# Twelve slots in place of nine in the ring of raw weights of a streaming encoder layer

## The chip, the cores and the metric

The kernel runs on all eight NeuronCores of one Trainium2 chip as eight independent programs with the same instructions and different data. The time is the device time in microseconds (us) of the slowest core, and the median of several runs is taken. In the profile each core has a span of its own, from its first to its last instruction; the time of a run lies a little above the longest span.

## The reference

One inference step of one hybrid layer, for a prompt of 512 frames and eight sampled streams of 16 frames. Cut to what matters:

```python
xn = rms_norm(x, p['norm_mix_pre'])
z = xn @ p['w_in']                       # (1024 x 11288): queries, keys, values, gates of three mixers
fq, fk, fv, ff, lx, lg, gq, gk, gv, glr, gog, mg = jnp.split(z, _split_points(), axis=-1)
...   # forgetting attention (8 heads), RG-LRU with a short convolution, gated linear attention (4 heads)
proj = jnp.einsum('btnc,ncd->btnd', branches, p['w_branch'])    # 3 x 1024 x 1024
mix = jnp.sum(gates * proj, axis=2) @ p['w_out']                # 1024 x 1024
x = x + rms_norm(mix, p['norm_mix_post'])
hn = rms_norm(x, p['norm_mlp_pre'])
u = jnp.square(jax.nn.relu(hn @ p['w_up'])) @ p['w_down']       # 1024 x 4096, 4096 x 1024
x = x + rms_norm(u, p['norm_mlp_post'])
```

Everything is float32, and the weights are used once: each core reads all of them, about 96 MB.

## The kernel before

Each core owns 80 frames and computes keys, values and states of the history before them as well. A weight matrix is cut into **units** of 128 partitions by 1024 floats (512 KB); there are 184 of them, numbered in the order of use in the list `UNITS`. A unit passes through three engines:

- SP issues the load of the raw unit into a slot of the ring `w_raw` (`unit`, L359 to L361).
- ScalarE (ACT) rounds it to the matmul's format into one of five slots of `w_hi` (`hi_after`, L853). It waits for the landing, and for TensorE to be done with the unit five before.
- VectorE (DVE) writes the rounding error over the raw unit in place (`w_lo`, L1210). TensorE then multiplies activations, also split in two parts, with both: three passes a unit. When it is done with a unit it raises `pe_unit`.

A unit that serves only the 80 own frames takes six matmuls of 512 columns (L513); one of a key or an LRU channel block (L527) and one of the values (L537) also serve the history and take several times as long.

The ring has nine slots. SP's instructions stand in one order, that of the units, and SP stops at the first load whose slot is not free. Slots and waits come from a small table that is made ahead of the program:

```python
TAIL0 = XN_LAST + NRAW
for u_ in range(NU):
    turn_ = (u_ - TAIL0) % (NRAW + NTAIL)
    added_ = u_ >= TAIL0 and turn_ < NTAIL
    SLOT.append(NRAW + turn_ if added_ else (u_ if u_ < TAIL0 else TAIL0 + turn_ - NTAIL) % NRAW)
    ...
    FREED_BY.append(before_[-1] if before_ else XN_LAST if added_ else None)
...
def unit(u):
    if FREED_BY[u] is not None:
        sp.wait_ge(pe_unit, FREED_BY[u] + 1)
    sp.dma_start(raw_of(u), wu_d[u]).then_inc(raw_in[SLOT[u]], 16)
```

Up to unit 100 (`XN_LAST`, the last that reads the normalized input) a unit thus waits for the unit nine before it. After unit 100 the memory of the normalized input is dead, and eight more slots (`w_raw_tail`) join: from there on the ring has seventeen. What follows unit 100 is called the tail here: three units of the second branch, the third branch (104 to 111), the output projection (112 to 119), the up projection (120 to 151) and the down projection (152 to 183). In it every unit takes six matmuls.

Two places matter below. In the first 60 us, units 10 to 13 are the first half of the queries (`q`, 0), 14 and 15 the first values, 16 to 19 the second half of the queries. ACT's order there is: round units 15, 16 and 17, then scale the first queries out of PSUM (L876), then round unit 18. TensorE transposes these queries (L550) after the first of four blocks of the values. In the tail, after the output projection, ACT rounds unit 121, squares the first half of the result (L1136), rounds unit 122, squares the second half (L1140) and takes the root; DVE then forms the residual sum (L1624), and TensorE transposes it (L812) and starts the up projection.

POOL (GpSimd) issues the loads of caches, gates and residuals and the stores of the states on a queue of its own.

Of the kernel before, what the change touches and what calls it, by code (L numbers as in the profile page):

```python
# [71 lines left out]
NU = len(UNITS)  # L72
AT_UNIT = {u: i for i, u in enumerate(UNITS)}

NRAW = 9
NTAIL = 8
NSP = 5
NZ = 3
# [23 lines left out]
XN_LAST = AT_UNIT[("gv", GLA_H - 1, 1)]  # L102
TAIL0 = XN_LAST + NRAW
SLOT, NTH, FREED_BY = [], [], []
# [4 lines that stand above are left out]
    NTH.append(SLOT.count(SLOT[-1]))  # L109
# [18 lines left out]
def build(nc):  # L128
# [34 lines left out]
    with ExitStack() as ctx:  # L163
        def sb(name, shape, dt=F32):
            return ctx.enter_context(nc.sbuf_tensor(name, shape, dt))

        def sems(names):
            return [ctx.enter_context(nc.semaphore(n)) for n in names.split()]
# [24 lines left out]
        WH = sb("w_hi", [P, NSP, D], F32R)  # L193
        with nc.sbuf_tensor("w_lo", [P, NRAW, D], F32R) as WL:
            pass
        raw = sb("w_raw", [P, NRAW, D])
        GE = sb("gates", [OWN, 3, D])
# [73 lines left out]

        raw_in = sems(" ".join(f"raw_in{i}" for i in range(NRAW)))

# [1540 lines left out]
```

## Time and profile before

| what | us |
|---|---|
| time, median of 3 runs (540.91 to 542.66) | 541.07 |
| time of the profiled execution | 539.91 |
| longest span in it (core 2) | 538.1 |
| shortest span in it (core 1) | 532.8 |
| TensorE busy on core 2 | 504.5 (94%) |
| VectorE busy | 399.9 (74%) |
| ScalarE busy | 340.8 (63%) |
| loads of `w_raw`, median from issue to landing | 6.8 |
| loads of `w_raw_tail`, median from issue to landing | 18.5 |

The times of engines are sums over the span. A busy TensorE is modelled from pipelined matmuls, so a short loss shows as a larger distance between two matmul starts rather than as idle time. In the page's row of forty slices (13.45 us each) the DMA engines are full in slice 2, go down to 0.2 in between, and are full from slice 31 to slice 39.

### The profile page before, as it was taken

What the parts mean: (1) busy time and instruction counts of PE and PEld (TensorE: products, weight loads), DVE (VectorE), ACT (ScalarE), POOL (GpSimd) and SP (SyncE); (2) the same over time, 40 slices, a digit from 0 to 9 for tenths busy, and PEclk for the clock granted to TensorE, in tenths of its full rate; (3) what the DMA queues carried; (4) which work ended last, traced back from release to release, by engine and by line L of the source; (5) the groups of instructions that cost most, each with busy time, mean ns of one, the idle gap of its engine ahead of it and who ended that gap; (6) DMA issues with size and microseconds to landing.
All of it is one profiled execution on the core that took longest, in us unless ns stands there. A gap on an engine that the chain in (4) does not pass through costs nothing.

```text
span 538.1 us, 7108 instructions; the slowest of 8 cores (532.8 to 538.1 us)
## 1 busy us (share of the span) xinstructions
PE 504.5 (94%) x2658; PEld 381.1 (71%) x2658; DVE 399.9 (74%) x570; ACT 340.8 (63%) x478; POOL 56.0 (10%) x86
## 2 busy tenths in 40 slices
PE   2599899999999999999999999999999969999995
PEld 2367777779777977787668779797796646666653
DVE  2645968777587769766977975856648989998785
ACT  5658546473658365745699684555736669887673
POOL 2423010011003000200000010000000002231000
PEclk9999999999999999999999999999999989999998
DMA  8957959433742574316853793824329999999992
GB/s 226 332 156 254 271 143 323 139 107 113 240 153 100 107 223 156 104 42 206 250 178 104 223 252 129 231 85 156 118 65 311 294 332 341 326 331 328 339 329 77
DMA packets 31030, 110.21 MB, mean 205 GB/s; under 512 B 3872, under 2 KB 4224, under 8 KB 30740
## 3 DMA queue, kind: packets, MB, share of 16 engines
q1 hardware_dynamic: 27972, 99.65, 58.1%
q0 software_dynamic: 3024, 10.10, 7.1%
q8 instruction: 21, 0.34, 0.3%
q14 instruction: 13, 0.11, 0.1%
HBM read 107.35 MB, written 2.39 MB: 204 GB/s over the span
## 4 chain that ended last, share of the span: by engine, by line
PE 61%; DVE 12%; ACT 11%; DMA 9%; issue 6%; SPq 1%; DVEq 0%; ACTq 0%
PE psum L513 26%; PE psum L527 17%; PE psum L537 9%; DMA w_raw<-in_wu 6%; ACT w_hi L853 4%; DMA w_raw_tail<-in_wu 4%; DVE w_lo L1210 2%; DVE arena_b L1339 1%; PE psum L631 1%; DVE small L1307 1%; DVE arena_a L1304 1%; PE psum L565 1%; PE psum L601 1%; PE psum L778 1%; DVE arena_b L1334 1%
## 5 line engine op out<-in xcount | busy, mean ns | idle before, releaser
L1210 DVE TENSOR_TENSOR w_lo<-w_raw,w_hi 128x1024 fp32r<-128x1024 f32 x145 | 179.6, 1271 | 43.5 <-ACT w_hi L853 33.3
L853 ACT CAST w_hi<-w_raw 128x1024 fp32r<-128x1024 f32 x140 | 143.1, 1047 | 88.2 <-PE psum L527 47.6
L527 PE MATMUL psum<-xn_hi_lo,w_hi 128*128 128x512 f32 x320 | 103.5, 404 | 11.0 <-DVE xn_hi_lo L1239 6.5
L537 PE MATMUL psum<-w_hi,xn_hi_lo 128*128 128x256 f32 x512 | 94.4, 286 | 0.4 <-DVE arena_a L1219 0.4
L537 PEld LDWEIGHTS psum<-w_hi,xn_hi_lo 128*128 128x128 f32 x512 | 80.2, 191 | 2.4 <-DVE arena_a L1219 1.6
L527 PEld LDWEIGHTS psum<-xn_hi_lo,w_hi 128*128 128x128 f32 x320 | 61.0, 192 | 28.6 <-issue 8.4
L537 PE MATMUL psum<-w_lo,xn_hi_lo 128*128 128x256 f32 x256 | 72.4, 283 | 0.0
L513 PE MATMUL psum<-w_hi,xn_hi_lo 128*80 128x512 f32 x208 | 68.2, 409 | 0.0
L527 PE MATMUL psum<-xn_hi_lo,w_lo 128*128 128x512 f32 x160 | 63.5, 397 | 0.0
L513 PE MATMUL psum<-w_hi,mix_x_hi_lo 128*80 128x512 f32 x160 | 51.5, 403 | 1.5 <-DVE w_lo L1210 0.7
L1210 DVE TENSOR_TENSOR w_lo_tail<-w_raw_tail,w_hi 128x1024 fp32r<-128x1024 f32 x39 | 49.1, 1289 | 4.1 <-ACT w_hi L853 3.7
L537 PEld LDWEIGHTS psum<-w_lo,xn_hi_lo 128*128 128x128 f32 x256 | 49.0, 191 | 0.0
L853 ACT CAST w_hi<-w_raw_tail 128x1024 fp32r<-128x1024 f32 x39 | 40.5, 1048 | 11.3 <-DMA w_raw_tail<-in_wu 8.5
L513 PEld LDWEIGHTS psum<-w_hi,xn_hi_lo 128*80 128x80 f32 x208 | 29.8, 148 | 17.0 <-issue 2.7
L513 PE MATMUL psum<-w_hi,arena_a_r 128*80 128x512 f32 x128 | 40.1, 394 | 0.7 <-DVE w_lo L1210 0.3
L513 PE MATMUL psum<-w_lo,xn_hi_lo 128*80 128x512 f32 x104 | 40.8, 392 | 0.0
L527 PEld LDWEIGHTS psum<-xn_hi_lo,w_lo 128*128 128x128 f32 x160 | 30.8, 192 | 6.5
L513 PEld LDWEIGHTS psum<-w_hi,mix_x_hi_lo 128*80 128x80 f32 x160 | 23.1, 150 | 14.0 <-issue 1.9
L513 PE MATMUL psum<-w_hi,branch_hi_lo 128*80 128x512 f32 x96 | 32.0, 415 | 0.0
L513 PEld LDWEIGHTS psum<-w_hi,arena_a_r 128*80 128x80 f32 x128 | 18.3, 148 | 12.9 <-DVE w_lo_tail L1210 2.0
L513 PEld LDWEIGHTS psum<-w_lo,xn_hi_lo 128*80 128x80 f32 x104 | 15.4, 148 | 8.5
L925 ACT ACTIVATE arena_a<-arena_a,small 80x768 f32<-80x768 f32 x8 | 7.5, 937 | 21.2 <-DVE small L1308 21.1
(273 smaller groups left out, 712.5 us busy)
## 6 DMA issues: line engine op xcount, KB each, us to landing
w_raw<-in_wu SPq DMA_DIRECT2D x145, 512.0 KB, 6.8
w_raw_tail<-in_wu SPq DMA_DIRECT2D x39, 512.0 KB, 18.5
arena_a<-in_ck POOLq DMA_DIRECT2D x4, 512.0 KB, 6.2
arena_a<-in_vp POOLq DMA_DIRECT2D x4, 512.0 KB, 7.4
arena_b<-in_xt SPq DMA_DIRECT2D x4, 432.0 KB, 8.1
lru_w<-in_wax POOLq DMA_DIRECT2D x8, 128.0 KB, 2.8
arena_a<-in_s POOLq DMA_DIRECT2D x1, 1024.0 KB, 9.9
out_gs_new<-arena_a POOLq DMA_DIRECT2D x1, 1024.0 KB, 11.8
```

Source lines behind the costliest of these rows:

```text
L513: mm = pe.matmul(out, src(2 * i + kk, x), w[:, kk * HALF:(kk + 1) * HALF], start=(i == 0 and kk == 0 and j == 0), stop=(i == parts - 1 and ...
L527: mm = pe.matmul(bank, w_[w][:, k, :], XHL[:, k, x, :], start=(i == 0), stop=(i == len(passes) - 1))
L537: mm = pe.matmul(H2[:, t * 2 * P:(t + 1) * 2 * P], XHL[:, k, x, t * P:(t + 1) * P], w(u + k // 4)[:, (k % 4) * 256:(k % 4 + 1) * 256], sta ...
L565: mm = pe.matmul(A56[0:FROWS, 0:T], w[:, k, :], XHL[:, k, x, :], start=(i == 0), stop=(i == len(passes) - 1))
L601: pe.matmul(OFOX[h % 2], VN[:, t, cols], PT[:, t * OWN:(t + 1) * OWN], start=(t == 0), stop=False)
L631: mm = pe.matmul(A56[:, i * T:(i + 1) * T], WAX[:, n % 2, i, :], XC[:, n % 2, :], start=True, stop=True)
L778: mm = pe.matmul(out[:, lo_:hi_], SST[:, i, half], GQ[:, lo_:hi_], start=False, stop=(i == NSEG - 1))
L853: act.copy(high(u), raw_of(u)).then_inc(w_hi, 1)
L925: act.activation(S[:, h % 2, :], S[:, h % 2, :], ACT.Exp, bias=so[:, at:at + 1], accum_out=so[:, at + 1:at + 2]).then_inc(p_exp, 1)
L1210: dve.tensor_tensor(low(u), raw_of(u), high(u).bitcast(F32), ALU.subtract).then_inc(w_lo, 1)
L1304: dve.scalar_tensor_tensor(out=s, in0=A56[0:OWN, 0:KEYS], scalar=DH_SCALE, in1=MASK, op0=ALU.mult, op1=ALU.add).then_inc(s_sb, 1)
L1307: st(dve.tensor_reduce(so[:, at + 2:at + 3], s, AX.X, ALU.max))
```

## The change

The constant of the ring goes from nine to twelve. Everything that depends on it is derived: three more semaphores, three more slots of 4 KB per partition, `TAIL0` (109 to 112), and the table of slots and waits. No instruction of ACT, DVE, TensorE or POOL is added, removed or moved; some of them read another slot.

```diff
-NRAW = 9
+NRAW = 12
```

On SP, the loads of raw weights, the first difference: the list of `w_raw` and `w_raw_tail` loads with their wait on `pe_unit`, before (-) and now (+).

```order
 L375 DMA ident<-in_ident 128x128
 L375 DMA fox_parts<-in_mask 80x768
+L361 DMA w_raw<-in_wu 128x1024 x3
 L361 DMA w_raw<-in_wu 128x1024 [waits pe_unit] x100
 L361 DMA w_raw_tail<-in_wu 128x1024 [waits pe_unit] x8
-L361 DMA w_raw<-in_wu 128x1024 [waits pe_unit] x9
+L361 DMA w_raw<-in_wu 128x1024 [waits pe_unit] x12
```

Three loads, those of units 9, 10 and 11, lose their wait and follow the attention mask at once. The hundred behind them, up to unit 111 in place of 108, wait for the unit twelve before in place of nine; then come the eight of the tail slots, and from there on the ring has twenty slots in place of seventeen.

On ACT, in the first 60 us, the rounding of units 15, 16 and 17 (the first three rows), then the scaling of the first queries, then unit 18; `raw_in` is the landing of a slot. Before:

```order
L853 CAST w_hi<-w_raw 128x1024 [waits pe_unit,raw_in6]
L853 CAST w_hi<-w_raw 128x1024 [waits pe_unit,raw_in7]
L853 CAST w_hi<-w_raw 128x1024 [waits pe_unit,raw_in8]
L876 ACTIVATE arena_a<-psum,rnorm_tok 80x512 [waits pe_unit]
L853 CAST w_hi<-w_raw 128x1024 [waits pe_unit,raw_in0]
```

Now:

```order
L853 CAST w_hi<-w_raw 128x1024 [waits pe_unit,raw_in3]
L853 CAST w_hi<-w_raw 128x1024 [waits pe_unit,raw_in4]
L853 CAST w_hi<-w_raw 128x1024 [waits pe_unit,raw_in5]
L876 ACTIVATE arena_a<-psum,rnorm_tok 80x512 [waits pe_unit]
L853 CAST w_hi<-w_raw 128x1024 [waits pe_unit,raw_in6]
```

The order is the same; units 15 to 17 stood in the last three of nine slots, which units 6 to 8 had left, and stand in slots 3 to 5 of twelve, which units 3 to 5 have left.

## Rows read from the trace of the kernel before

**Rows 1.** Waits of TensorE, core 2: who for whom, us in total, times, longest.
```profile
PE psum L812 <- DVE arena_b L1624: 3.2, 1, 3.2
PE psum L550 <- issue: 1.4, 1, 1.4
PE psum L513 <- DVE w_lo_tail L1210: 0.6, 2, 0.3
```

**Rows 2.** Stretches, core 2: busy us (instructions) of five engines, clock, DMA share, GB/s.
```profile
80.00:92.00 12.00, 11.98 (x76) 9.03 (x75) 10.57 (x14) 9.30 (x15) 0.00 (x0) 1.00 1.01 318
...
350.00:398.00 48.00, 47.35 (x306) 41.20 (x305) 25.66 (x49) 25.92 (x53) 0.00 (x0) 0.96 0.30 100
...
500.00:527.00 27.00, 26.27 (x110) 15.55 (x109) 21.60 (x20) 18.78 (x20) 0.00 (x0) 1.00 0.96 329
436.50:439.30 2.80, 2.73 (x7) 1.65 (x8) 2.29 (x5) 0.87 (x1) 0.00 (x0) 0.50 1.03 326
```

**Rows 3.** ACT in order of time: start, duration, instruction [idle before it <- releaser].
```profile
60.43 1.05 ACT L853 CAST w_hi<-w_raw 128x1024 fp32r<-128x1024 f32 x1 [3.40 <-DMA w_raw<-in_wu]
61.78 1.05 ACT L853 CAST w_hi<-w_raw 128x1024 fp32r<-128x1024 f32 x1 [0.30 <-DMA w_raw<-in_wu]
62.73 0.68 ACT L876 ACTIVATE arena_a<-psum,rnorm_tok 80x512 f32<-80x512 f32 x1
```

**Rows 4.** TensorE in order of time around the first transpose of queries.
```profile
59.06 0.39 PE L537 MATMUL psum<-w_hi,xn_hi_lo 128*128 128x256 f32 x2
...
61.80 0.28 PE L537 MATMUL psum<-w_lo,xn_hi_lo 128*128 128x256 f32 x1
63.51 0.47 PE L550 MATMUL psum<-ident,arena_a 80*128 80x80 f32 x4 [1.43 <-issue]
```

**Rows 5.** SP in order of time: issues of raw units (start, from first to last end).
```profile
41.41 5.79 SPq L361 DMA_DIRECT2D w_raw<-in_wu  x2
...
366.18 11.51 SPq L361 DMA_DIRECT2D w_raw<-in_wu  x5
...
384.87 1.72 SPq L361 DMA_DIRECT2D w_raw<-in_wu  x2
...
398.48 0.33 SPq L361 DMA_DIRECT2D w_raw<-in_wu  x1
```

**Rows 6.** ACT in order of time, between output and up projection.
```profile
430.24 1.05 ACT L853 CAST w_hi<-w_raw 128x1024 fp32r<-128x1024 f32 x1 [0.38 <-DMA w_raw<-in_wu]
431.19 0.58 ACT L1136 ACTIVATE gates<-psum 80x512 f32<-80x512 f32 x1
...
432.18 1.04 ACT L853 CAST w_hi<-w_raw 128x1024 fp32r<-128x1024 f32 x1 [0.31 <-DMA w_raw<-in_wu]
433.13 0.59 ACT L1140 ACTIVATE gates<-psum 80x512 f32<-80x512 f32 x1
...
435.85 0.57 ACT L1151 CAST mix_x_hi_lo<-psum 128x160 fp32r<-128x160 f32 x2 [0.78 <-PE psum L812]
```

**Rows 7.** The same wait of TensorE on core 1.
```profile
PE psum L812 <- DVE arena_b L1624: 1.9, 1, 1.9
```

**Rows 8.** The stretch behind that wait on core 1, columns as in rows 2.
```profile
431.50:434.50 3.00, 2.97 (x11) 1.99 (x12) 2.25 (x4) 0.92 (x2) 0.00 (x0) 0.56 0.93 295
```

**Rows 9.** TensorE in order of time in the down projection.
```profile
514.82 0.39 PE L513 MATMUL psum<-w_lo,arena_a_r 128*80 128x512 f32 x1
515.51 0.46 PE L513 MATMUL psum<-w_hi,arena_a_r 128*80 128x512 f32 x1 [0.30 <-DVE w_lo L1210]
...
524.71 0.40 PE L513 MATMUL psum<-w_lo_tail,arena_a_r 128*80 128x512 f32 x1
525.20 0.69 PE L513 MATMUL psum<-w_hi,arena_a_r 128*80 128x512 f32 x2
```

**Rows 10.** POOL in order of time: the store of the states.
```profile
406.49 0.60 POOL L479 DMA_DIRECT2D out_gs_new<-arena_a  x1 [82.33 <-DVE arena_a L1554]
```

**Rows 11.** DMA issues of the page: count, KB each, median us to landing.
```profile
out_gs_new<-arena_a POOLq DMA_DIRECT2D x1, 1024.0 KB, 11.8
```

## The prediction

> **What bounds the kernel now.** I read the waits of TensorE first, then the stretches, then ACT, SP and TensorE in order of time around each wait. TensorE is busy for 94% of the span (table above), so only what it loses can be won. Its waits show three places where a load may stand behind the loss: 1.4 us before the transposes of the first queries, 3.2 us before those of the residual sum, and 0.6 us in two waits for a lower half of the weights [rows 1]. A fourth does not show as idle time: late in the down projection single matmuls start too far apart [rows 9].
>
> The stretches say where a deeper ring could help at all. From 350 to 398 us the DMA engines are 0.30 busy; from 500 to 527 us they are 0.96 busy at 329 GB/s [rows 2]. A unit of 524,288 bytes takes 1.59 us at that rate. So the ring binds before 398 us (the engines have time, SP waits for a slot), and the engines bind behind it.
>
> **The change part by part.**
>
> *First queries, 62 us.* ACT sits idle for 3.40 us until a unit lands and 0.30 us for the next; these are units 16 and 17. Only then does it scale the first queries, from 62.73 to 63.41 us [rows 3]. TensorE had them ready in PSUM when it went on to the values at 59.06 us; it ends the first block of those at 62.08 (61.80 + 0.28) and waits 1.43 us until 63.51 [rows 4]. Now units 16 and 17 wait for units 4 and 5. In the run before, units 13 and 14 had these waits: they were issued at 41.41 and at 46.87 (41.41 + 5.79 less the 0.33 us of an issue) [rows 5]. Unit 17 is then issued more than 13 us before ACT rounds unit 16 today (60.43), and would have to take far longer than a full load at 1.59 us a unit explains to be late for 58 us. The scaling then starts at about 59.3, when the queries are done, and ends near 60.0, 2 us ahead of 62.08. The 1.43 us go. Next in line is the block of values itself, which TensorE works on anyway. **1.4 us**; nothing if the loads of the 40s bunch up, 1.43 at most.
>
> *Head start of the tail.* SP issued five units from 366.18 to 377.69, two from 384.87 to 386.59, and the next, unit 108, at 398.48 [rows 5]. By the new table the last of the five waits (the end of unit 96) releases unit 108, the two others units 109 and 110. All three are thus issued 12 to 21 us earlier, while the engines are 0.30 busy [rows 2]. The next ten are released together at 398.5, as ten were before. So the full stretch begins with three units fewer to move: 3 x 1.59 = 4.8 us earlier for every unit behind, once and not once a turn, as the rate stays that of the engines. What TensorE makes of it:
>
> - Output projection: one wait of 0.3 us for a lower half [rows 1] goes. **0.3 us.**
> - Residual sum: ACT rounds units 121 and 122 on landing (0.38 and 0.31 us idle), and each delays a square behind it: the second starts at 433.13 [rows 6]. With both units 4.8 us earlier the squares wait for TensorE alone. What is left of the wait of 3.2 us is bounded from two sides: nothing goes if the chain on DVE sets it, and core 1, where the loads are earlier, keeps 1.9 us [rows 7]. I take core 1's. **1.3 us**, from 0 to 1.3.
> - Down projection: a matmul that waits starts 0.69 us after the one before (514.82 to 515.51) in place of about 0.23, the last 0.49 (524.71 to 525.20) [rows 9]. There are five such pairs, which lose 1.57 us, and the matmul behind each loses about 0.07 more. **1.9 us**, from 0 to 1.9. To run dense, TensorE must have its last weights as much earlier as it is itself ahead: 1.4 + 0.3 + 1.3 + 1.9 = 4.9 us. The loads are ahead by 4.8 and by the 1.4 us by which the tail starts sooner, 6.2 in all. That is enough by a margin of 1.3 us, and this margin is the thinnest point of the sum.
>
> *All else.* Units 9 to 11 come behind everything that the start needs in SP's order, so I cost them at nothing; the first 30 us are bound by the loads ahead of them. POOL's queue keeps its order. From 80 to 92 us the engines are full [rows 2], but TensorE is busy for 11.98 of these 12.00 us on core 2; I take nothing there.
>
> Sum: 1.4 + 0.3 + 1.3 + 1.9 = 4.9 us. The profiled execution took 539.9 us with a span of 538.1: 535.0 by its own time. The median of the runs is 1.2 us higher, so 541.07 - 4.9 = **536.1, say 536.0 us**.
>
> A rule against this change: the Trainium skill, Perfetto Trace Analysis, section What "DMA-bound" means, says that a kernel bound on its DMA engines is helped by large descriptors. Taken alone, it makes more slots worth nothing in the tail, which is rival A. The row of 350 to 398 us stands against that, since there the bound is the ring.
>
> **The rivals.**
>
> *A, no gain in the tail.* The engines are full from 398 us on, on all cores at once; if the memory behind them and not a core's own engines set the rate, three units fetched early are made up for by slower ones later, and the five pairs and the wait for the residual sum stay. For it: the rate of 329 GB/s does not move over the tail. Against it: the bytes left to move are fewer by 1.6 MB on each core. Then only 1.4 and perhaps 0.3 us go: 539.5.
>
> *B, no gain at all.* The loads of the 40s and 50s bunch up behind POOL's, so that units 16 and 17 are late again, and A holds as well: 541.
>
> *C, the clock.* Behind the wait of 3.2 us the granted clock is 0.50 (the level of 1.2 GHz) for 2.8 us [rows 2]; before it TensorE stood idle. If the shorter wait keeps it at 1.00, these 2.8 us of matmuls take 1.4: 541.07 - 4.9 - 1.4 = 534.7. Against it: core 1 waits only 1.9 us and falls to 0.56 over 3 us as well [rows 8]. The Trainium skill, TensorE: Matmul & The Clock Gate, section HAM oscillation, has idle gaps bring the clock down; by that rule a short enough gap would spare it, and core 1's row says that 1.9 us is not short enough.
>
> *D, slower.* The place is ACT's wait for the store of the states ahead of L1151. POOL issues the store of 1 MB at 406.49 [rows 10], and it takes 11.8 us [rows 11], so it lands near 418.3; ACT needs it only behind the rounding that it starts at 434, and works on L1151 at 435.85 [rows 6], 1.7 us sooner after the sum. Cover: about 14 us. With SP's queue fuller the store gets a smaller share of full engines. It decides once it takes more than 26 us, over twice as long as now, and each us beyond that is lost: at three times its time, 35 us, 9 less the 4.9 won, or 545. Nothing in the rows points to such a fall; the engines were full before, too.
>
> **How the numbers follow.** Forecast 0.64 (its own range 534.9 to 537.8: from the full sum plus a part of the clock to the tail's terms halved), A 0.16, B 0.09, C 0.07, D 0.04. About 0.3% (1.6 us) is what a measurement of this kernel can tell from no change. Forecast and C are faster by more, A lies at the border and I give two thirds of it to faster: 0.64 + 0.07 + 0.11 = 0.82. Same: 0.05 + 0.09 = 0.14. Slower 0.04. The range goes from C with a little room, 533.9, to A, 539.5; B, D and a part of C are left out.
>
> **What would show it.** The wait of L550 behind the first values is gone, and ACT no longer waits for a landing near 60 us. Units 108 to 110 are issued between 375 and 386 us. The wait at L812 is near 1.9 us on core 2. No matmul pair of the down projection is more than 0.3 us apart, and ACT does not wait for landings there at the end. The prediction is wrong if the last weights land less than 4 us earlier than now, if the wait at L812 stays at 3.2, or if a later wait of ACT or DVE takes the time back between 64 and 398 us, where I count on TensorE being bound by its own work.

## The result and the profile after

| | nine slots | twelve slots |
|---|---|---|
| median of the runs, us | 540.99 (539.97 to 542.66, 4 runs) | 536.02 (535.95 to 536.93, 4 runs) |
| ratio | 1 | 0.9909, 95% interval 0.9882 to 0.9936 |
| the profiled execution, us | 539.91 | 536.93 |
| span of its slowest core (core 2 in both), us | 538.1 | 535.0 |

In some executions the cores of one die show a lower clock than the others and the time is longer; medians, ratios and intervals in this document leave these out.

Twelve slots win 5.0 us in the median. The profiled execution wins 3.0: its slowest core also loses something that the forecast did not hold, and the two profiled executions lie on different sides of their medians. The spans of the cores show which core that is (core, span, mean granted clock):

```profile
core 0: 532.9 us, clock 0.992
core 1: 532.0 us, clock 0.991
core 2: 535.0 us, clock 0.986
core 3: 531.0 us, clock 0.990
...
core 7: 531.8 us, clock 0.990
```

Core 2 stands 2 to 4 us behind all others, and it has the lowest clock of the eight. The waits of its TensorE answer to [rows 1] (who for whom, us in total, times, longest):

```profile
PE psum L812 <- DVE arena_b L1624: 1.9, 1, 1.9
PE psum L778 <- DVE arena_a L1548: 1.3, 2, 0.6
PE psum L550 <- ACT arena_a L876: 1.2, 1, 1.2
...
PE psum L513 <- DVE w_lo_tail L1210: 0.3, 1, 0.3
```

The wait of L550 with the name "issue" is gone; the one of the same line that is left here also stands in the trace of before, at another place. L812 fell from 3.2 to 1.9. One wait for a lower half is left of two.

On SP, unit 108 is issued at 375.37 us and units 109 and 110 from 386.37, where 108 alone had come at 398.48 [rows 5]; unit 111 follows at 399.69:

```profile
375.37 0.33 SPq L361 DMA_DIRECT2D w_raw<-in_wu  x1
...
386.37 1.71 SPq L361 DMA_DIRECT2D w_raw<-in_wu  x2
```

At the first queries ACT scales them at 59.45 us, where before it began at 62.73 [rows 3], and no idle time ahead of it ends with a DMA:

```profile
56.17 3.00 ACT L853 CAST w_hi<-w_raw 128x1024 fp32r<-128x1024 f32 x3
59.45 0.68 ACT L876 ACTIVATE arena_a<-psum,rnorm_tok 80x512 f32<-80x512 f32 x1 [0.28 <-PE psum L513]
60.04 1.03 ACT L853 CAST w_hi<-w_raw 128x1024 fp32r<-128x1024 f32 x1
```

Behind the output projection ACT no longer waits for a landing ahead of a square (L1136, L1140); both wait for TensorE [against rows 6]:

```profile
430.70 0.59 ACT L1136 ACTIVATE gates<-psum 80x512 f32<-80x512 f32 x1 [0.28 <-PE psum L513]
...
433.50 0.59 ACT L1140 ACTIVATE gates<-psum 80x512 f32<-80x512 f32 x1 [1.17 <-PE psum L513]
```

The stretches of core 2 answer to [rows 2] (busy us and instructions of five engines, clock, DMA share, GB/s):

```profile
350.00:398.00 48.00, 47.36 (x288) 40.55 (x287) 25.04 (x48) 23.36 (x48) 0.00 (x0) 0.89 0.33 99
372.00:376.00 4.00, 4.00 (x20) 3.05 (x19) 1.33 (x2) 1.07 (x3) 0.00 (x0) 0.66 0.42 135
376.00:380.00 4.00, 4.00 (x8) 2.07 (x8) 2.50 (x3) 2.26 (x4) 0.00 (x0) 0.50 0.46 135
380.00:384.00 4.00, 4.00 (x12) 3.15 (x11) 1.75 (x2) 3.85 (x6) 0.00 (x0) 0.56 0.00 0
...
433.00:437.00 4.00, 1.62 (x8) 0.77 (x7) 3.93 (x9) 3.13 (x7) 0.00 (x0) 1.00 0.97 302
500.00:527.00 27.00, 27.00 (x119) 17.33 (x118) 22.54 (x20) 18.39 (x20) 0.00 (x0) 1.00 0.76 267
```

Two things are to be seen. From 500 to 527 us TensorE is busy without a gap (27.00 for 26.27), with 119 matmuls in place of 110, while the DMA engines have run out of work before the end (0.76 for 0.96). And from 372 to 384 us the granted clock lies between 0.50 and 0.66, near the lower of its two levels (1.2 GHz); from 350 to 398 us its mean is 0.89, where it was 0.96. The same stretch on core 0, which waits just as long ahead of it, holds 1.00:

```profile
376.00:380.00 4.00, 4.00 (x18) 3.30 (x18) 2.31 (x3) 3.78 (x6) 0.00 (x0) 1.00 0.41 131
```

Core 0 does 18 matmuls there, core 2 does 8.

### The profile page after: what moved, and what is told of

Read it like the earlier page. It is cut to its first block, busy times and chain, and to the rows that moved or that the text cites. A ratio compares the mean times of both kernels' runs of the same rounds, so it can differ in the third digit from the quotient of the medians.

```text
span 535.0 us, 7108 instructions; the slowest of 8 cores (531.0 to 535.0 us)
## 1 busy us (share of the span) xinstructions
PE 504.5 (94%) x2658; PEld 383.0 (72%) x2658; DVE 400.1 (75%) x570; ACT 340.8 (64%) x478; POOL 55.9 (10%) x86
## 4 chain that ended last, share of the span: by engine, by line
PE 68%; DVE 14%; ACT 9%; issue 5%; DMA 2%; SPq 1%; DVEq 0%; ACTq 0%
PE psum L513 31%; PE psum L527 17%; PE psum L537 11%; ACT w_hi L853 4%; DVE w_lo L1210 2%; DMA w_raw<-in_wu 2%; DVE w_lo_tail L1210 2%; DVE arena_b L1339 1%; PE psum L631 1%; DVE small L1307 1%; DVE arena_a L1304 1%; PE psum L565 1%; PE psum L601 1%; PE psum L550 1%; PE psum L778 1%
## 5 line engine op out<-in xcount | busy, mean ns | idle before, releaser
L1210 DVE TENSOR_TENSOR w_lo<-w_raw,w_hi 128x1024 fp32r<-128x1024 f32 x152 | 188.7, 1275 | 41.6 <-ACT w_hi L853 29.5
L853 ACT CAST w_hi<-w_raw 128x1024 fp32r<-128x1024 f32 x147 | 149.9, 1047 | 79.1 <-PE psum L527 47.3
L527 PE MATMUL psum<-xn_hi_lo,w_hi 128*128 128x512 f32 x320 | 104.5, 408 | 12.7 <-DVE xn_hi_lo L1239 7.1
L537 PE MATMUL psum<-w_hi,xn_hi_lo 128*128 128x256 f32 x512 | 94.2, 286 | 0.0
L527 PEld LDWEIGHTS psum<-xn_hi_lo,w_hi 128*128 128x128 f32 x320 | 61.6, 194 | 31.3 <-issue 10.3
L537 PEld LDWEIGHTS psum<-w_hi,xn_hi_lo 128*128 128x128 f32 x512 | 80.3, 191 | 1.3 <-DVE arena_a L1219 0.2
L537 PE MATMUL psum<-w_lo,xn_hi_lo 128*128 128x256 f32 x256 | 72.4, 283 | 0.0
L527 PE MATMUL psum<-xn_hi_lo,w_lo 128*128 128x512 f32 x160 | 63.8, 399 | 0.0
L537 PEld LDWEIGHTS psum<-w_lo,xn_hi_lo 128*128 128x128 f32 x256 | 49.0, 192 | 0.0
L1210 DVE TENSOR_TENSOR w_lo_tail<-w_raw_tail,w_hi 128x1024 fp32r<-128x1024 f32 x32 | 40.1, 1295 | 1.2 <-ACT w_hi L853 1.1
L853 ACT CAST w_hi<-w_raw_tail 128x1024 fp32r<-128x1024 f32 x32 | 33.6, 1049 | 7.7 <-PE psum L513 6.0
L527 PEld LDWEIGHTS psum<-xn_hi_lo,w_lo 128*128 128x128 f32 x160 | 31.0, 194 | 6.5
```

What stands on the lines that cost most here:

```text
L527: mm = pe.matmul(bank, w_[w][:, k, :], XHL[:, k, x, :], start=(i == 0), stop=(i == len(passes) - 1))
L537: mm = pe.matmul(H2[:, t * 2 * P:(t + 1) * 2 * P], XHL[:, k, x, t * P:(t + 1) * P], w(u + k // 4)[:, (k % 4) * 256:(k % 4 + 1) * 256], sta ...
L853: act.copy(high(u), raw_of(u)).then_inc(w_hi, 1)
L1210: dve.tensor_tensor(low(u), raw_of(u), high(u).bitcast(F32), ALU.subtract).then_inc(w_lo, 1)
```

## The experiments

Two questions were open. Does the tail gain from the three units fetched early, as the forecast had it, or from the depth of the ring within the tail? And what brings the clock down at 372 us?

In the tables below, the medians are those of one call, whose kernels ran side by side. "Late pairs" are neighbouring matmuls behind 455 us that start more than 0.12 us further apart than their kind does; the number is what they lose together, as a mean over the eight cores of the trace. "Last weights" is the landing of unit 182, also a mean over the cores. Both come from one trace of each kernel.

### Twelve slots without the head start, and the head start alone

```diff
 # no_head_start
-                if FREED_BY[u] is not None:
-                    sp.wait_ge(pe_unit, FREED_BY[u] + 1)
+                freed = FREED_BY[u]
+                if 108 <= u <= 110:
+                    freed = XN_LAST
+                if freed is not None:
+                    sp.wait_ge(pe_unit, freed + 1)
 # head_start_only has in its place
+                if 9 <= u < 108:
+                    freed = u - 9
```

> Twelve slots, but units 108 to 110 still wait for the end of unit 100, as they did with nine; every other unit waits as twelve slots let it. Theory (the head start of three units pays the tail): the first queries keep their 1.4 us, but units 108 to 110 are issued near 397 us, the last unit lands only some 1.4 to 2 us earlier than with nine slots, about five late pairs of matmuls stay in the down projection and the wait of L812 goes back toward 3.2 us on core 2: 541.0 - 1.4 = 539.5 us. Rival (the depth of the ring inside the tail pays, by covering late landings; the head start is beside the point): 536.0 us as with twelve slots, no late pairs.

> Twelve slots, but units 9 to 107 wait for the unit nine before them, as with nine slots; only from unit 108 on may a unit use the slots added. Theory (two gains that add): the landing wait of ACT near 60 us and the 1.4 us wait of L550 are back on the even cores, and the tail keeps what it gains: 536.0 + 1.4 = 537.4 us, or a little more where the thin margin of the down projection, now short of nothing (its loads start 1.4 us later and so does TensorE), opens a pair. Rival (the extra slots early on do nothing that lasts; time won at 62 us is lost again before the end): 536.0 us.

Both first ran on another chip, where TensorE lost clock on every core: 0.91 on core 4 from 447 to 480 us, 3 us of work, and 0.81 on cores 0 and 1, 6 us. The first row is that stretch of no_head_start, the second the same stretch of the later run of the same kernel:

```profile
447.00:480.00 33.00, 33.00 (x152) 21.70 (x151) 31.48 (x29) 27.50 (x34) 8.73 (x6) 0.91 1.00 329
```

```profile
447.00:480.00 33.00, 33.00 (x160) 21.41 (x159) 32.90 (x30) 28.37 (x36) 9.70 (x6) 1.00 1.00 323
```

At about the same rate of the DMA engines (329 and 323 GB/s) TensorE does 8 matmuls fewer. The late pairs were gone from seven of eight cores even without the head start, as I read it because the slower TensorE gave the loads time. The medians (542.69 and 544.03, nine slots beside them 544.17) tell nothing. Only what lies before 447 us can be read: without the head start L812 waited 2.8 to 3.4 us on three of cores 4 to 7, with the head start alone 1.9 on all. So both kernels ran once more, with ten and twelve slots beside them.

> The kernel of no_head_start once more, since TensorE had lost 3 us of clock between 447 and 480 us on every core there, which gave the loads time. Theory (the head start of three units pays the tail): where the clock is 1.00 from 447 to 480 us, the last unit lands 1 to 2 us earlier than with nine slots at most, two to five late pairs of matmuls (1 to 2 us) stay in the down projection, and the wait of L812 is above 1.9 us on some cores; 539.5 us or 3.5 more than the kernel of twelve slots beside it. Rival (the ring's depth within the tail pays): no late pairs, equal to twelve slots.

> The kernel of head_start_only once more, for the same reason. Theory: ACT waits for the landing of units 16 and 17 near 60 us again and TensorE 1.4 us at L550 on the even cores; the wait of L812 is 1.9 us on all; as TensorE and the loads both come 1.4 us later into the tail than with twelve slots, the down projection is as dense as there: 537.4 us, or 1.4 more than the kernel of twelve slots beside it. Rival (the first gain does not last): equal to twelve slots.

> Twelve slots, unchanged, beside the three others: 536 to 538 us; no or one late pair on most cores, no landing wait near 60 us, and on one to four cores a granted clock down to 0.5 between 372 and 384 us.

| same call | median, us | ratio to nine slots (95%) | wait of L812 | late pairs | last weights |
|---|---|---|---|---|---|
| nine slots (trace of before) | 543.49 | 1 | 1.9 to 3.4 | 1.58 us | 524.1 |
| twelve, no head start | 541.68 | 0.9965 (0.9941 to 0.9988) | 1.9 to 3.0 | 2.18 us | 525.3 |
| head start alone | 539.43 | 0.9942 (0.9919 to 0.9966) | 1.9 | 0.38 us | 522.3 |
| twelve slots | 536.69 | 0.9894 (0.9871 to 0.9917) | 1.9 | 0.39 us | 520.7 |

The row of nine slots has its median from this call, the rest from its trace. Without the head start the tail is as it was. These are waits and matmuls of core 4 of that kernel, whose lines are moved by three (L815 is L812):

```profile
PE psum L815 <- DVE arena_b L1627: 2.6, 1, 2.6
```

```profile
428.31 1.05 ACT L856 CAST w_hi<-w_raw 128x1024 fp32r<-128x1024 f32 x1 [1.39 <-DMA w_raw<-in_wu]
...
431.44 1.05 ACT L856 CAST w_hi<-w_raw 128x1024 fp32r<-128x1024 f32 x1 [0.24 <-DMA w_raw<-in_wu]
...
519.18 0.40 PE L516 MATMUL psum<-w_lo_tail,arena_a_r 128*80 128x512 f32 x1
520.11 0.70 PE L516 MATMUL psum<-w_hi,arena_a_r 128*80 128x512 f32 x2 [0.53 <-DVE w_lo_tail L1213]
```

ACT waits for landings ahead of the square again, and the pair at 520.11 is 0.93 us apart. The ring is as deep as with twelve slots; three units are missing from the time before 398 us, and that decides. The rival falls. The kernel takes 5.0 us more than twelve slots, where 3.5 were expected. Its first queries still gain 1.4 us, so TensorE comes earlier there; the last weights do not (525.3 against 524.1), and the late pairs are 0.6 us more, one trace against one. Against nine slots the median wins 1.8.

The head start alone keeps the tail's gain and gives 4.1 us of the 6.8 that twelve slots give in this call: 2.7 short, where 1.4 were expected. It does so although unit 108 is issued only at 384 to 389 us (374 to 376 with twelve slots), since unit 107 ahead of it in SP's order waits as with nine: what counts is that three units are in before 398 us. Of its first queries the trace says more than was expected. Unit 17 landed before 61 us on seven cores, and those lost 0.2 us there at most. Core 7 shows the whole wait (L553 is L550, L879 is L876):

```profile
59.47 1.05 ACT L856 CAST w_hi<-w_raw 128x1024 fp32r<-128x1024 f32 x1 [2.06 <-DMA w_raw<-in_wu]
62.19 1.05 ACT L856 CAST w_hi<-w_raw 128x1024 fp32r<-128x1024 f32 x1 [1.68 <-DMA w_raw<-in_wu]
63.14 0.68 ACT L879 ACTIVATE arena_a<-psum,rnorm_tok 80x512 f32<-80x512 f32 x1
...
63.92 0.47 PE L553 MATMUL psum<-ident,arena_a 80*128 80x80 f32 x4 [1.46 <-issue]
```

Its span is 537.0 us, the longest of the eight. So the 1.4 us are not lost on the even cores as such, but on whichever core gets unit 17 behind 61 us, and here that core sets the time. The next core took 536.1, so this wait explains at most 0.9 of the 2.7 us. The rest is not shown; in this trace the clock also fell near 375 us on six of eight cores, where it did so on two in that of twelve slots beside it. The two parts give 1.8 + 4.1 = 5.9 of 6.8 us; by their intervals they may well add up to the whole.

### Eleven and ten slots

The edit is `NRAW = 11` and `NRAW = 10`.

> Eleven slots. Theory (each slot added is one unit less in the full stretch, 1.59 us, until TensorE is dense): 3.2 us of head start; with the 1.4 us of the first queries the loads are 4.6 us ahead where 4.9 are wanted: 536.0 + 0.3 = 536.3, at most 537 us, with one or two late pairs at the end of the down projection. Rival (a threshold: the third slot is what lets units 108 to 110 past the end of unit 100): near 539.5 us, as with no head start.

> Ten slots. Theory: 1.6 us of head start and 1.4 us of the first queries (if one slot is enough for those) put the loads 3.0 us ahead of 4.9: 536.0 + 1.9 = 537.9 us, up to 539, with several late pairs left in the down projection. Rival (a threshold): 539.5 to 541 us.

> Ten slots once more. Theory (1.59 us of the tail for each slot until TensorE is dense): the wait of L812 at 1.9 us on most cores, one to four late pairs (0.5 to 1.5 us) in the down projection, 537.9 to 539 us, or 2 to 3 more than twelve slots beside it. Rival (a threshold at the third slot): as no_head_start_b.

Eleven and ten slots first ran in the call with the clock loss; their times (542.92 and 544.16, from one and two executions) tell no more than the others there. The waits before 447 us do: with both, L812 waited 1.9 us on cores 4 to 7, so one unit fetched early is already enough for the residual sum there. The second run of ten slots took 540.72 us, ratio 0.9957 (0.9937 to 0.9978). Expected were 2 to 3 us more than twelve slots; it was 4.0. L812 waited 1.9 us on five cores and 2.2 to 2.4 on three, but the late pairs were 2.36 us, as many as without any head start, and the last weights came at 524.2. From core 2:

```profile
519.46 0.40 PE L513 MATMUL psum<-w_lo,arena_a_r 128*80 128x512 f32 x1
520.76 0.68 PE L513 MATMUL psum<-w_hi,arena_a_r 128*80 128x512 f32 x2 [0.90 <-DVE w_lo L1210]
```

The gain for each slot is thus not the even 1.59 us that was expected of the time. My reading, which no run isolates, is that a unit fetched early is first spent on the residual sum and on the time by which TensorE itself comes earlier, and only what is left reaches the down projection. A threshold at the third slot is out for the residual sum, which is mostly mended by the first. For the down projection it is open: in time and in late pairs ten slots are as twelve without the head start (0.9957 and 0.9965, 2.36 and 2.18 us), as the rival had it, and how eleven do where the clock holds was not measured.

### The clock at 372 us

In head 2 of the gated linear attention TensorE waits 0.64 us at L778 for DVE, on every core, with nine slots and with twelve. On core 2 of the kernel with twelve slots the clock falls 1.6 us behind it (TensorE in order of time):

```profile
371.74 0.39 PE L778 MATMUL psum<-arena_a 128*128 128x16 f32 x2 [0.64 <-DVE arena_a L1548]
...
373.43 0.63 PE L513 MATMUL psum<-w_lo,branch_hi_lo 128*80 128x512 f32 x1
```

A matmul of this shape takes 0.40 us at full clock (at 519.46 in the rows above) and 0.63 here. The edit puts work into that wait:

```diff
+                if h == 3:
+                    head_square(2)
                 # ... gates of head 3
                 fills(fill[2])
+                if h == 2:
+                    fills(fill[3])
                 pe.wait_ge(at_sb, h + 1)
                 # ... output matmuls, L774 and L778
-                fills(fill[3])
-                head_square(h)
+                if h != 2:
+                    fills(fill[3])
+                    head_square(h)
```

> The kernel with twelve slots once more, unchanged, beside the two that follow: 536.0 us, with the slowest core about 2.7 us behind the other seven and a granted clock of about 0.5 there between 372 and 384 us.

> Twelve slots, and on TensorE in head 2 of the gated linear attention the block of unit 96 is put ahead of the output matmuls (L774 and L778), and the square of head 2 behind the gates of head 3, so that TensorE has work while VectorE makes what L778 waits for. Theory (the wait of 0.6 to 0.8 us at L778 brings the clock down on one or two cores, and that core sets the time): no core falls to 0.5 between 372 and 384 us, the slowest core's span comes down to that of the others, near 532: about 533.5 us. Rival (the clock falls whatever the order is, or the small matmuls around L764 to L778 bring it down): one or two cores still fall, 536.0 us.

> Nine slots with the same change of order in head 2. Theory (the clock falls there with nine slots too, on a core that is late anyway): the profiled kernel with nine slots lost only 1.4 us there on its slowest core, so 539.5 to 540.5 us. Rival (the order is beside the point): 541.0 us.

> Twelve slots with the changed order in head 2 once more, to see whether its gain and its clock hold. Theory (the wait of L778 brings the long falls of the clock): again no core stands at 0.5 for longer than about 4 us between 370 and 386 us, where 5 of 24 cores did so in the three traces of twelve slots in the old order; ratio to nine slots near 0.987, below the 0.990 of twelve slots alone. Rival (the falls come by chance, and the first trace happened to have none of the long ones): one or two cores stand at 0.5 for 6 us or more, ratio near 0.990.

| | median, us | ratio to nine slots (95%) | cores with a fall at 370 to 386 us | of these 6 us or more at 0.5 |
|---|---|---|---|---|
| twelve slots, three traces | 537.77 in the first call | 0.9904 (0.9886 to 0.9923) | 8 of 24 | 5 |
| twelve, new order | 535.72 in the same call | 0.9871 (0.9849 to 0.9892) | 3 of 8 | 0 |
| twelve, new order, again | 536.48 (nine slots beside it 543.18) | 0.9864 (0.9824 to 0.9904) | 4 of 8 | 0 |
| nine slots, new order | 541.60 in the first call (nine slots beside it 543.10) | 0.9979 (0.9963 to 0.9996) | 5 of 8 | 0 |

Twelve slots unchanged took 1.8 us more than the 536.0 expected, with four cores fallen where one was expected. The first rows are core 1 of that trace, the second core 3 with the new order, the worst of each:

```profile
372.00:376.00 4.00, 4.00 (x12) 2.61 (x12) 0.89 (x2) 1.54 (x3) 0.00 (x0) 0.55 0.32 80
376.00:380.00 4.00, 4.00 (x9) 2.39 (x8) 2.00 (x3) 2.78 (x4) 0.00 (x0) 0.50 0.29 118
380.00:384.00 4.00, 4.00 (x13) 3.14 (x13) 2.25 (x6) 3.29 (x8) 0.00 (x0) 0.67 0.00 0
```

```profile
372.00:376.00 4.00, 4.00 (x26) 3.12 (x24) 3.16 (x6) 1.49 (x4) 0.00 (x0) 1.00 0.60 190
376.00:380.00 4.00, 4.00 (x13) 2.97 (x12) 2.51 (x3) 3.92 (x6) 0.00 (x0) 0.59 0.30 117
380.00:384.00 4.00, 4.00 (x18) 3.27 (x18) 2.25 (x6) 3.29 (x8) 0.00 (x0) 0.98 0.00 0
```

The clock lost is (1 - clock) x 4 us, summed: 5.1 us on the one, 1.7 on the other. The wait of L778 in head 2 is gone, and with it the long falls; falls as such are not. So the expectation that no core falls was wrong, and in its absolute time the rival came nearer (536.0 expected, 535.72 measured, where the theory said 533.5). But twelve slots in the old order took 537.77 beside it and not 536, so the new order gives 2.0 of the 2.5 us that the theory had for it, and no long fall came. Over the seven traces of the old order with the clock at 1.00 from 447 to 480 us there are 21 falls on 56 cores, 14 of them long; over the three of the new order 12 falls on 24 cores, none long. The two intervals of the time overlap between 0.9886 and 0.9892, so the time alone would leave a doubt.

Nor is all of the time the clock's. From the first matmul of the keys (L527) of head 2 to that of head 3, core 0, whose clock held in both, takes 30.76 us in the old order (the first two rows, 345.26 to 376.02) and 29.86 in the new (the last two):

```profile
345.26 0.73 PE L527 MATMUL psum<-xn_hi_lo,w_hi 128*128 128x512 f32 x2
...
376.02 0.73 PE L527 MATMUL psum<-xn_hi_lo,w_hi 128*128 128x512 f32 x2
```

```profile
345.86 0.73 PE L527 MATMUL psum<-xn_hi_lo,w_hi 128*128 128x512 f32 x2
...
375.72 0.71 PE L527 MATMUL psum<-xn_hi_lo,w_hi 128*128 128x512 f32 x2
```

The order thus wins 0.9 us here without the clock, 0.64 of it the wait itself. If this reaches the end of the program, it leaves 1.1 of the 2.0 us to the clock; no run separates the two. With nine slots the order gives 1.5 us by the medians of the call, by its size what the theory had (0.5 to 1.5), but its cause is not shown: the same 0.9 us is in it, and in its trace five cores fell where one did in the old order. Twelve slots in the new order are the fastest kernel of this study.

What brings the clock down here stays open. In the three traces of twelve slots it is cores 1 and 2, then 0 to 3, then 3 and 5. The Trainium skill, TensorE: Matmul & The Clock Gate, section HAM oscillation, has idle gaps bring the clock down. The traces agree only in part. The long falls went with the gap; but the gap is there on all 24 cores, and 16 of them held 1.00, and the 12 falls of the new order came with no wait of TensorE in the 30 us ahead of them. The same 0.64 us stands in head 3 too, near 404 us, and there 2 cores fell of the 80 in these ten traces.

## Why the prediction was right, and where it was not

The forecast of 536.0 and the median of 536.02 agree better than their parts do, and that is luck. By the forecast's own figures 541.07 - 4.9 is 536.17, and in the two later calls beside nine slots twelve won 5.3 and 6.8 us.

*First queries, 1.4 us: right.* Unit 17 lands at 52.53 us on core 2 (61.76 before), and the wait is gone from all cores in all traces of twelve slots. The experiment adds that this term belongs to the core whose unit 17 comes last.

*Output projection, 0.3 us: wrong.* The term took one of the two waits for a lower half [rows 1] for a late landing. It is still there, at 424.90 us, and no load stands behind it: unit 114 landed at 410.34 and ACT rounded it at 418.54. DVE is what is late. It works without a break, and the lower halves stand behind the two operations of the merge (L1373, L1377):

```profile
421.08 1.22 DVE L1210 TENSOR_TENSOR w_lo_tail<-w_raw_tail,w_hi 128x1024 fp32r<-128x1024 f32 x1
422.21 0.68 DVE L1373 SCALAR_TENSOR_TENSOR gates<-gates,psum 80x512 f32<-80x512 f32 x1
422.93 0.69 DVE L1377 TENSOR_TENSOR gates<-gates 80x512 f32<-80x512 f32 x1
423.54 2.35 DVE L1210 TENSOR_TENSOR w_lo_tail<-w_raw_tail,w_hi 128x1024 fp32r<-128x1024 f32 x2
```

The order of DVE could have been read before, too. The wait that did go was the second of the two, at 521.86 us in the down projection, where the forecast had it among the five pairs already. So the step was counted twice as well as placed wrongly.

*Residual sum, 1.3 us: right*, 3.2 to 1.9 on core 2 and 1.9 on all eight cores; without the head start it came back on five. What is left is DVE's chain, as the bound from core 1 [rows 7] said.

*Down projection, 1.9 us: right on core 2 in its size, wrong in its margin.* Core 2 has no late pair. But the forecast had the loads 6.2 us ahead with 1.3 to spare; unit 182 came 5.4 us earlier on core 2 (521.22 for 526.61) and 4.7 in the mean of the cores (1.0 on core 1, 8.1 on core 3). In the two other traces of twelve slots the mean is 2.8 and 3.4 us earlier than in the one of nine, under the 4 us that the forecast had set as a sign of being wrong. Nothing was to spare: ACT waits for landings from 514 us on, where it was said that it would not, and on core 7 of the same trace one pair is 1.07 us apart:

```profile
516.19 1.05 ACT L853 CAST w_hi<-w_raw_tail 128x1024 fp32r<-128x1024 f32 x1 [0.89 <-DMA w_raw_tail<-in_wu]
```

```profile
521.99 0.40 PE L513 MATMUL psum<-w_lo,arena_a_r 128*80 128x512 f32 x1
523.06 0.68 PE L513 MATMUL psum<-w_hi,arena_a_r 128*80 128x512 f32 x2 [0.67 <-DVE w_lo L1210]
```

In the two other traces of twelve slots the cores lose 0.4 and 0.5 us in the mean, and one core 1.9. The Trainium skill, Perfetto Trace Analysis, section Optimization Strategy, says that a gap which keeps coming back on the engine that should be busy can mean too few buffers. The trace agrees as far as the late pairs go (1.58 us to 0.24). The run without the head start adds that it matters when the buffers are filled: with the same twelve it had 2.18.

*The clock: not in the sum.* The forecast asked whether a later wait of ACT or DVE would take time back between 64 and 398 us. None did, but on core 2 the mean clock of 350 to 398 us fell from 0.96 to 0.89, which is 0.07 x 48 = 3.4 us. Against it stands that the clock held behind the wait of L812 on this core (1.00 from 433 to 437 us), as rival C would have it; on core 0 it was 0.80 from 430 to 434, so C did not come about for the kernel. In the records of before 436.5 to 439.3 had cost 1.4 us [rows 2]. Of the terms that came true, 1.4 + 1.3 + 1.9 = 4.6, the clock thus took back 3.4 - 1.4 = 2.0 and left 2.6, about the 3.1 us by which the span fell.

There is one more fall on core 2 that nine slots did not have there. The first row is the stretch with twelve slots, the second a wait with nine:

```profile
277.70:281.10 3.40, 3.21 (x13) 2.38 (x14) 3.33 (x6) 3.37 (x6) 0.00 (x0) 0.50 0.30 116
```

```profile
PE psum L753 <- DVE arena_a L1527: 0.8, 1, 0.8
```

It took 1.3 us of TensorE's lead, from 1.5 to 0.2, and cost nothing in the end: behind it the wait of 0.8 us at L753 and one of 0.4 at L537 for DVE were gone, and at 293 us the lead was 1.7.

The median fell by more than the span, 5.0 us. The profiled run of nine slots lay 1.1 us under its median, that of twelve 0.9 over. So the forecast of 536.0 met the median with terms of which 0.3 was not there, and with a loss of clock on the slowest core that it did not name; had that core held its clock (535.0 - 3.4 = 531.6 us), the other cores' 531 to 533 us would have set the time.

*Rivals A, B and D fell.* A had the late pairs and the wait for the residual sum stay; the late pairs went from 1.58 us to 0.24, the wait to 1.9 us on all cores, and the last weights came 4.7 us earlier in the mean. The Trainium skill, Perfetto Trace Analysis, section What "DMA-bound" means, names large descriptors for a kernel bound on its DMA engines. No descriptor was changed here and the tail gained, so that rule taken alone did not settle what more slots could win. B needed units 16 and 17 late again. D's place, ACT's L1151, waits 0.34 us for TensorE and not for the store:

```profile
435.79 0.57 ACT L1151 CAST mix_x_hi_lo<-psum 128x160 fp32r<-128x160 f32 x2 [0.34 <-PE psum L812]
```

## What to carry to other kernels

Where a stretch is bound by its transfers and the one before it is not, buffers pay by what they let in before the full stretch begins: count the units and multiply by the time of one, then subtract what TensorE itself will be earlier. What is left is the margin, and with one near zero single cores still wait. Before a short wait is put down to a landing, read when that tile landed and what stood ahead of it on the engine that made it.

## What was not expected of the hardware

After one and the same wait of 0.64 us the granted clock fell to 0.5 on some cores and not on others, on some for 3 us and on others for 6 to 10; it cost the core up to 5.1 us of clock, as much as three slots won. The last weights of one execution, the same program on every core, landed as far apart as 521.9 and 529.5 us (no head start, second run); the two latest cores, 1 and 6, are those that had lost 5.1 us of clock near 375. And a loss of clock can hide a shortage of data: where TensorE lost 3 to 6 us between 447 and 480 us, seven cores of eight had no late pairs even without the head start, and the time was no shorter.
